# Norms of a two-layer decoder trunk: a projection tile ended in column halves, a first piece scaled from PSUM by two engines, half of the normalising on ScalarE, and transpose banks released at ScalarE's read

## The chip, the cores and the metric

The kernel runs on one core of a Trainium2 chip. The metric is the device time of the program in microseconds (us); lower is better.

## The reference

The reference computes two layers over one sequence of 256 tokens with 1024 channels, all in float32. Layer 0 mixes tokens by native sparse attention (NSA), layer 1 by multi-head latent attention (MLA); a dense SwiGLU FFN (hidden size 2816) follows each. Every sub-layer normalises its input, modulates it by a shift and a scale that are projections of a conditioning vector `c`, and adds its gated output to the residual stream:

```python
y = x * rsqrt(mean(x**2, axis=-1) + 1e-6) * gain       # RMS norm
h = y * (1 + scale) + shift                            # adaLN; shift, scale, gate from silu(c) @ ada_w
x = x + gate * sub_layer(h)                            # NSA, FFN, MLA, FFN in turn
```

## The kernel before, in words

Tokens lie in two tiles (t = 0, 1) of 128 partitions; channels are cut into KD = 8 blocks of 128 (k). Every float32 product is done in three fp32r matmuls: an operand is split into a high part and the rest (`w_hi`, `w_lo`; `st_hi`, `st_lo`), and high x high, high x low and low x high are added up (`three`, L1783 to L1785). The tokens are the stationary operand, the weights the moving one, up to 512 columns.

Weights come through a ring. SP's queue loads them into `raw`; ScalarE copies a slot into `w_hi` (`high`, L757; `high_to(n)` does all slots below n that are not done yet) and VectorE subtracts into `w_lo` (`low`, `low_to`, L1102). A slot of the ring of four can be rewritten when TensorE has counted it in `slot_used`. Each engine's order is written out by hand, and a call of `high_to` or `low_to` in it says where the conversions go. The slots of a stage have names: OUT0 (8 slots, the NSA output projection), UP0, DOWN0 (first FFN), IN1 and INB1 (4 slots each, MLA input projection), OUT1, UP1, DOWN1.

There are four norms, called 0 to 3 here: 0 at the start, 1 before the first FFN, 2 before the MLA projection, 3 before the second FFN. A norm goes through all engines:

- VectorE adds the gated projection to x in four parts (`update_x`, L1229 and L1237), two column halves n times two token tiles; TensorE ends the last unit's tile 0 ahead of tile 1, so that tile 0 can be added early (`last_unit`, L1811, for the output projections; `feed_forward` has the same for its own end).
- ScalarE squares each part as it is ready and sums the squares (`squares_of_x`, L775). `before_norm` puts the conversions of the next weight slots around that.
- VectorE adds the sums, computes the roots in ten small instructions (`reciprocal_roots`) and scales x into `scratch` in four parts (`normalise_x`, L1142); the first two release TensorE.
- TensorE transposes blocks of `scratch` into the two banks `tp` (L1808), in five pieces of 1, 1, 2, 2 and 2 blocks (`PIECES`). ScalarE applies scale and shift into `tfull` (L794) and rounds that to `st_hi` (L797), and VectorE takes the rest into `st_lo` (L1153, `scaled_low`), which releases the bank and the products of the piece.
- While it waits, TensorE runs dummy matmuls (L1856): 21 behind the projection and 5 behind the transposes of the first two pieces (`norm_start`; one dummy is two records). Then, ahead of the products of piece m, it waits for the piece and transposes piece m + 2 (`st_wait`).

Norm 0 has four pieces of two blocks (`FIRST_PIECES`), whose scale and shift come piece by piece from the first projections of `c`; weights and projections still arrive by DMA there. `ada_sum` (L1186) adds up the other projections of `c` on VectorE, from a ring that POOL's queue fills; `reduce_row` (L1959) sums a gate row over the partitions on TensorE, and VectorE copies it out (`ada_row`, L1209 and L1210).

## Time and profile before

| | us |
|---|---|
| median of 3 runs | 739.67 (738.63 to 740.7) |
| profiled execution | 739.5 (its span; the page gives no other time for it) |
| TensorE busy | 701.4 |
| VectorE busy | 530.6 |
| ScalarE busy | 373.5 |
| POOL busy | 89.6 |

The profile is of one execution. Times in its rows count from the start of the span. A matmul's row is longer than its share of TensorE, because matmuls overlap; the share is the distance from one start to the next. "Idle before" is the time for which an engine stood ahead of an instruction, with what ended it.

### The profile page before, as it was taken

The numbers are of one execution on the slowest core, as the hardware profiler recorded it, in microseconds if no ns is written. First come the engines' busy times: TensorE is split into PE (matmuls) and PEld (weight loads), VectorE is DVE, ScalarE is ACT, GpSimd is POOL, SyncE is SP. The second block draws the span as 40 slices with busy tenths as digits, with TensorE's granted clock in tenths as the row PEclk, the third lists the DMA queues.
The fourth block names the chain that finished last, engine by engine and source line by source line (L and its number), as shares of the span: only waits on it lengthen the run. The fifth ranks groups of instructions, "written<-read, shape, count | busy, mean of one in ns | idle before, by whom it ended". The sixth has DMA issues, their size and how long they took to land. (4 is left out here: it accounts for less than half of the span.)

```text
span 739.5 us, 10775 instructions
## 1 busy us (share of the span) xinstructions
PE 701.4 (95%) x3903; PEld 576.6 (78%) x3903; DVE 530.6 (72%) x998; ACT 373.5 (51%) x696; POOL 89.6 (12%) x175
## 2 busy tenths in 40 slices
PE   3799999998999999999999999889999999999997
PEld 2577778787878888878878887768888888878886
DVE  2346697999788889888786578978668754555544
ACT  2345566577437454444433379677565444444341
POOL 8020212000020111221211100600001000000000
PEclk9999999999999999999999999999999999999999
DMA  8997996032156999997788382601538766554621
GB/s 289 351 367 193 378 362 217 1 115 86 57 201 215 349 325 341 329 336 283 271 332 298 100 220 65 227 1 58 171 93 281 229 188 202 173 171 170 200 85 57
DMA packets 93742, 155.09 MB, mean 210 GB/s; under 512 B 5979, under 2 KB 68064, under 8 KB 93696
## 3 DMA queue, kind: packets, MB, share of 16 engines
q1 hardware_dynamic: 80768, 111.24, 45.6%
q0 software_dynamic: 12928, 43.24, 17.3%
q8 instruction: 28, 0.46, 0.2%
q14 instruction: 18, 0.15, 0.1%
HBM read 151.32 MB, written 1.05 MB: 206 GB/s over the span
## 5 line engine op out<-in xcount | busy, mean ns | idle before, releaser
L757 ACT ACTIVATE w_hi<-raw 128x1024 fp32r<-128x1024 f32 (+3 forms) x198 | 201.5, 1025 | 261.7 <-PE lin L1785 237.9
L1102 DVE TENSOR_TENSOR w_lo<-raw,w_hi 128x1024 fp32r<-128x1024 f32 (+3 forms) x198 | 233.3, 1186 | 117.9 <-ACT w_hi L757 117.5
L1783 PE MATMUL lin<-w_hi,st_hi 128*128 128x512 f32 (+2 forms) x568 | 226.3, 398 | 2.4 <-DVE w_lo L1102 2.0
L1785 PE MATMUL lin<-w_hi,st_lo 128*128 128x512 f32 (+2 forms) x568 | 219.2, 386 | 0.0
L1784 PE MATMUL lin<-w_lo,st_hi 128*128 128x512 f32 (+2 forms) x568 | 218.7, 385 | 0.0
L1783 PEld LDWEIGHTS lin<-w_hi,st_hi 128*128 128x128 f32 x568 | 107.3, 189 | 28.3 <-issue 6.2
L1785 PEld LDWEIGHTS lin<-w_hi,st_lo 128*128 128x128 f32 x568 | 107.3, 189 | 21.2
L1784 PEld LDWEIGHTS lin<-w_lo,st_hi 128*128 128x128 f32 x568 | 107.5, 189 | 19.4 <-issue 0.7
L613 POOL DMA_DIRECT2D ada_ring<-in_ada_w_dram x80 | 42.7, 534 | 378.6 <-DVE acc L1186 293.6
L1186 DVE SCALAR_TENSOR_TENSOR acc<-ada_ring,cond_b,acc 128x1024 f32<-128x1024 f32 x64 | 81.9, 1280 | 3.0 <-DMA ada_ring<-in_ada_w_dram 2.8
L1783 PE MATMUL lin<-w_hi,hid_hi 128*128 128x512 f32 x176 | 70.1, 398 | 0.0
L1785 PE MATMUL lin<-w_hi,hid_lo 128*128 128x512 f32 x176 | 69.0, 392 | 0.0
L1784 PE MATMUL lin<-w_lo,hid_hi 128*128 128x512 f32 x176 | 68.5, 389 | 0.0
L1785 PEld LDWEIGHTS lin<-w_hi,hid_lo 128*128 128x128 f32 x176 | 33.0, 188 | 7.7
L1784 PEld LDWEIGHTS lin<-w_lo,hid_hi 128*128 128x128 f32 x176 | 33.1, 188 | 7.3 <-issue 0.2
L1783 PEld LDWEIGHTS lin<-w_hi,hid_hi 128*128 128x128 f32 x176 | 33.1, 188 | 6.8 <-issue 0.2
L829 ACT ACTIVATE z<-z,nmax 128x128 f32<-128x128 f32 x64 | 28.4, 445 | 14.3 <-DVE nmax L1260 14.3
L794 ACT ACTIVATE tfull<-tp,ada_cols,scale_cols 128x256 f32<-128x256 f32 x32 | 16.6, 559 | 14.8 <-DVE scale_cols L1332 6.5
L1153 DVE TENSOR_TENSOR st_lo<-tfull,st_hi 128x512 fp32r<-128x512 f32 (+1 forms) x22 | 13.4, 607 | 12.8 <-ACT st_hi L797 12.6
L775 ACT ACTIVATE scratch<-x 128x512 f32<-128x512 f32 x16 | 10.0, 626 | 23.8 <-DVE x L1237 20.5
L1808 PE MATMUL tp<-ident,scratch 128*128 128x128 f32 x65 | 11.7, 307 | 9.5 <-DVE st_lo L1153 6.7
L1808 PE MATMUL tp<-ident,z 128*128 128x128 f32 x96 | 16.4, 281 | 3.4 <-ACT prob_t L837 3.4
(259 smaller groups left out, 853.0 us busy)
## 6 DMA issues: line engine op xcount, KB each, us to landing
raw<-in_ffn_w_in_dram SPq DMA_DIRECT2D x88, 512.0 KB, 5.2
ada_ring<-in_ada_w_dram POOLq DMA_DIRECT2D x80, 512.0 KB, 6.1
raw<-in_ffn_w_out_dram SPq DMA_DIRECT2D x22, 1024.0 KB, 5.3
raw<-in_nsa_w_in_dram SPq DMA_DIRECT2D x10, 1024.0 KB, 12.5
ada_first<-in_ada_w_dram SPq DMA_DIRECT2D x8, 1024.0 KB, 13.0
raw<-in_nsa_cmp_w_dram SPq DMA_DIRECT2D x4, 1024.0 KB, 8.5
raw<-in_nsa_w_out_dram SPq DMA_DIRECT2D x4, 1024.0 KB, 9.5
raw<-in_mla_w_out_dram SPq DMA_DIRECT2D x4, 1024.0 KB, 5.1
```

The lines of the kernel that those rows point to most:

```text
L613: pool.dma_start(ada_ring[:, n % ARING, :], ada_source(a)).then_inc(ada_landed[n % ARING], 16)
L757: nc.scalar.activation(part_of(w_hi, s), raw_part(s), ACT.Copy).then_inc(hi_ready, 1)
L775: nc.scalar.activation(scratch[:, (2 * n + t) * 512:(2 * n + t + 1) * 512], x[:, t, 512 * n:512 * n + 512], ACT.Square, accum_out=stat[:, ...
L794: ins = nc.scalar.activation(dst, src, ACT.Identity, scale=scale[:, k:k + 1], bias=shift[:, k:k + 1])
L829: e = nc.scalar.activation(prob_b[:, n % 3, c0:c0 + w], prob_b[:, n % 3, c0:c0 + w], ACT.Exp, bias=nmax[:, n % 4, t:t + 1], scale=-1.0, ac ...
L1102: nc.vector.tensor_tensor(part_of(w_lo, s), raw_part(s), part_of(w_hi, s).bitcast(F32), ALU.subtract).then_inc(lo_ready, 1)
L1153: nc.vector.tensor_tensor(st_lo[:, k0:k0 + nk, :], tfull[:, m % 2, 0:nk * S].rearrange("p (k s) -> p k s", k=nk), st_hi[:, k0:k0 + nk, :]. ...
L1186: nc.vector.scalar_tensor_tensor(total, ada_ring[:, n % ARING, :], cond_b[:, kt, 0:1], total, ALU.mult, ALU.add).then_inc(acc_summed, 1)
L1783: nc.tensor.matmul(bank, a_h, w_h, start=first, stop=False)
L1784: nc.tensor.matmul(bank, a_h, w_l, start=False, stop=False)
L1785: return nc.tensor.matmul(bank, a_l, w_h, start=False, stop=last)
L1808: ins = nc.tensor.transpose(tp[batch % 2][0:rows, n * P:(n + 1) * P], src, ident[:])
```

## The change

- The last tile of the two output projections (n = 1, t = 1) is computed in two column halves of 256 (`TAIL`). The left half goes into its old bank, the right half into the transpose bank that the next norm uses first. The right half's passes come last; the left half counts in `part_done` and is added to x on its own, so `update_x` has five parts there.
- ScalarE squares x in three instructions instead of four: tile 0 whole, tile 1 up to the cut, and the rest (cut at 768 columns, at norm 2 at 512).
- VectorE normalises columns 0 to 511 only; ScalarE does columns 512 to 1023 (`normalise_back`) once the roots are ready (`rooted`), and TensorE waits for them (`xn_back`) ahead of block 4.
- At norms 1 to 3 the first block is transposed twice, into both banks. From one ScalarE writes `st_hi` straight, with scale and shift; from the other VectorE computes the full value into `tfull` and then subtracts.
- For the other pieces a bank is free for the next transposes when ScalarE has read it (`tokens_scaled`), no longer when VectorE has finished the piece; and TensorE transposes piece m + 2 before it waits for piece m.
- The gate row of norm 1 is copied out by ScalarE. VectorE does the weight slots OUT0+7 to OUT0+9 earlier, and its last `ada_sum` for that row behind slot OUT0+7.
- At norm 2 the conversions of weight slots around the norm are placed anew: `high_to(s + 2)` behind the squares, where `high_to(s + 2)` and `high_to(s + 4)` stood, and VectorE's subtractions one piece later each.

```diff
+TAIL = 256
+RESID = (5, 4, 5, 4)
+RESID_BEFORE = (0, 5, 9, 14)
...
+TOKEN_RELEASE = ("high", "read", "scaled", "scaled", "scaled", "scaled")
...
-            def squares_of_x(k, n, tiles=range(T)):
-                for t in tiles:
+            def squares_of_x(k):
+                cut = D // 2 if k == 2 else D - TAIL
+                for part, (t, c0, c1) in enumerate(((0, 0, D), (1, 0, cut), (1, cut, D))):
                     if k == 0:
                         act.wait_ge(x_in_done, 16)
                     else:
-                        act.wait_ge(resid, 4 * (k - 1) + 2 * n + t + 1)
-                    nc.scalar.activation(scratch[:, (2 * n + t) * 512:(2 * n + t + 1) * 512],
-                                         x[:, t, 512 * n:512 * n + 512], ACT.Square,
-                                         accum_out=stat[:, 0, 2 * n + t:2 * n + t + 1]).then_inc(squares, 1)
+                        act.wait_ge(resid, RESID_BEFORE[k - 1] + (3, RESID[k - 1] - 1, RESID[k - 1])[part])
+                    nc.scalar.activation(scratch[:, t * D + c0:t * D + c1], x[:, t, c0:c1], ACT.Square,
+                                         accum_out=stat[:, 0, part:part + 1]).then_inc(squares, 1)
+            def normalise_back(k):
+                act.wait_ge(rooted, k + 1)
+                for t in range(T):
+                    back = scratch[:, t * D + D // 2:(t + 1) * D]
+                    ins = nc.scalar.activation(back, x[:, t, D // 2:D], ACT.Copy, scale=stat[:, 3, t:t + 1])
+                ins.then_inc(xn_back, 1)
             def scaled_high(batch, k0, nk, scale, shift=None):
...
-                link(ins)
+                ins.then_inc(tokens_scaled, 1)
+                act.wait_ge(tokens_scaled, count_before(TP_EMPTIED, batch + 1, "scaled"))
                 nc.scalar.activation(st_hi[:, k0:k0 + nk, :], tfull[:, parity, 0:nk * S].rearrange(
                     "p (k s) -> p k s", k=nk), ACT.Copy).then_inc(st_high, 1)
@@ -801,8 +811,15 @@
                 act.wait_ge(scales_ready, norm)
                 for m, (k0, nk) in enumerate(PIECES):
-                    scaled_high(batch0 + m, k0, nk, scale_cols[:, norm, k0:k0 + nk],
-                                ada_cols[:, shift_seg, k0:k0 + nk])
+                    if m == 0:
+                        scaled_count[0] += 1
+                        act.wait_ge(tp_filled, batch0 + 1)
+                        nc.scalar.activation(st_hi[:, k0, :], tp[batch0 % 2][:, 0:S], ACT.Identity,
+                                             scale=scale_cols[:, norm, k0:k0 + 1],
+                                             bias=ada_cols[:, shift_seg, k0:k0 + 1]).then_inc(st_high, 1)
+                    else:
+                        scaled_high(batch0 + m + 1, k0, nk, scale_cols[:, norm, k0:k0 + nk],
+                                    ada_cols[:, shift_seg, k0:k0 + nk])
...
                 if not column_halves:
                     high_to(s + 2)
-                squares_of_x(k, 0)
-                squares_of_x(k, 1, [0])
-                high_to(s + 2)
-                squares_of_x(k, 1, [1])
-                high_to(s + 4)
+                if k == 1:
+                    act.wait_ge(ada_red, ada_at(2))
+                    nc.scalar.activation(gate_rows[:, 0, 0:512], sc[0][:], ACT.Copy)
+                    nc.scalar.activation(gate_rows[:, 0, 512:D], sc[1][:], ACT.Copy).then_inc(ada_out, 1)
+                squares_of_x(k)
+                high_to(s + (2 if column_halves else 4))
+                normalise_back(k)
...
             before_norm(DOWN0 + FK, 2, True)
+            high_to(DOWN0 + FK + 2)
             modulated(2, T_H1, 6)
...
-            def normalise_x():
-                counts["squares"] += 2 * T
-                dve.wait_ge(squares, counts["squares"])
-                link(nc.vector.tensor_tensor(stat[:, 0, 0:T], stat[:, 0, 0:T], stat[:, 0, T:2 * T], ALU.add))
-                reciprocal_roots(T, [(T, D)])
-                for n in range(2):
-                    for t in range(T):
-                        ins = nc.vector.tensor_scalar(
-                            scratch[:, t * D + 512 * n:t * D + 512 * n + 512], x[:, t, 512 * n:512 * n + 512],
-                            stat[:, 3, t:t + 1], None, ALU.mult)
-                    ins.then_inc(xn_ready, 1)
+                return nc.vector.scalar_tensor_tensor(stat[:, out, first:first + n], a, 1.5 * c, y, ALU.add, ALU.mult)
+            def normalise_x(k):
+                dve.wait_ge(squares, 3 * (k + 1))
+                link(nc.vector.tensor_tensor(stat[:, 0, 1:T], stat[:, 0, 1:T], stat[:, 0, T:T + 1], ALU.add))
+                reciprocal_roots(T, [(T, D)]).then_inc(rooted, 1)
+                dve.wait_ge(rooted, k + 1)
+                for t in range(T):
+                    ins = nc.vector.tensor_scalar(scratch[:, t * D:t * D + D // 2], x[:, t, 0:D // 2],
+                                                  stat[:, 3, t:t + 1], None, ALU.mult)
+                ins.then_inc(xn_ready, 1)
...
-            def modulated(s):
-                low_to(s + 2)
+            def direct_low(norm, shift_seg, batch, k0):
+                m = counts["scaled"]
+                counts["scaled"] += 1
+                counts["st"] += 1
+                full = tfull[:, m % 2, 0:S]
+                dve.wait_ge(tp_filled, batch + 1)
+                nc.vector.tensor_scalar(full, tp[batch % 2][:, 0:S], scale_cols[:, norm, k0:k0 + 1],
+                                        ada_cols[:, shift_seg, k0:k0 + 1], ALU.mult, ALU.add).then_inc(tokens_read, 1)
+                dve.wait_ge(tokens_read, count_before(TP_EMPTIED, batch + 1, "read"))
+                dve.wait_ge(st_high, counts["st"])
+                nc.vector.tensor_tensor(st_lo[:, k0, :], full, st_hi[:, k0, :].bitcast(F32),
+                                        ALU.subtract).then_inc(st_ready, 1)
+            def modulated(norm, batch0, shift_seg, s, first=2):
+                low_to(s + first)
                 for m, (k0, nk) in enumerate(PIECES):
-                    scaled_low(k0, nk)
-                    if 1 <= m < 3:
-                        low_to(s + 2 + m)
+                    if m == 0:
+                        direct_low(norm, shift_seg, batch0 + 1, k0)
+                    else:
+                        scaled_low(k0, nk)
+                    if 1 <= m < 4:
+                        low_to(s + min(first + m, 4))
...
-            def update_x(unit, row, n, done, first_tile=None):
-                for t in range(T):
-                    if t == 0 and first_tile is not None:
-                        dve.wait_ge(part_done, first_tile)
-                    else:
-                        dve.wait_ge(*done)
-                    tmp = scratch[:, (2 * n + t) * 512:(2 * n + t + 1) * 512]
-                    ins = nc.vector.tensor_tensor(tmp, lin[2 * (unit % 2) + t][:],
-                                                  gate_rows[:, row, 512 * n:512 * n + 512], ALU.mult)
-                    if t == T - 1:
+            def update_x(unit, row, n, done, first_tile=None, next_batch=None):
+                banks = lin[2 * (unit % 2)], lin[2 * (unit % 2) + 1]
+                parts = [(banks[0], 0, 0, 512), (banks[1], 1, 0, 512)]
+                waits = [done if first_tile is None else (part_done, first_tile), done]
+                if next_batch is not None:
+                    parts[1:] = [(banks[1], 1, 0, TAIL), (tp[next_batch % 2], 1, TAIL, 512)]
+                    waits[1:] = [(part_done, first_tile + 1), done]
+                for (bank, t, c0, c1), wait in zip(parts, waits):
+                    dve.wait_ge(*wait)
+                    tmp = scratch[:, (2 * n + t) * 512 + c0:(2 * n + t) * 512 + c1]
+                    ins = nc.vector.tensor_tensor(tmp, bank[:, 0:c1 - c0],
+                                                  gate_rows[:, row, 512 * n + c0:512 * n + c1], ALU.mult)
+                    if t == T - 1 and c1 == 512:
                         ins.then_inc(unit_empty_dve, 1)
                         dve.wait_ge(unit_empty_dve, count_before(UNIT_EMPTIED, unit + 1, "dve"))
                     else:
                         link(ins)
-                    xs = x[:, t, 512 * n:512 * n + 512]
+                    xs = x[:, t, 512 * n + c0:512 * n + c1]
                     nc.vector.tensor_tensor(xs, xs, tmp, ALU.add).then_inc(resid, 1)
...
-            for last, n in ((5, 2), (6, 2), (7, 1), (8, 0)):
+            for last, n in ((5, 2), (6, 2), (8, 1)):
                 low_to(OUT0 + last)
+                if n == 1:
+                    modulation(1, 4)
                 ada_sum(n)
-            modulation(1, 4)
-            low_to(OUT0 + 9)
-            ada_row(2, 0)
+            low_to(OUT0 + 10)
             dve.wait_ge(ada_out, ada_at(2))
             update_x(U_OUT0, 0, 0, (slot_used, OUT0 + 4))
-            update_x(U_OUT0 + 1, 0, 1, (slot_used, OUT0 + 8), 1)
-            normalise_x()
-            modulated(UP0)
+            update_x(U_OUT0 + 1, 0, 1, (slot_used, OUT0 + 8), 1, T_HF0)
+            normalise_x(1)
+            modulated(1, T_HF0, 3, UP0)
...
-            update_x(U_DOWN0, 1, 0, (part_done, 2))
-            update_x(U_DOWN0 + 1, 1, 1, (slot_used, DOWN0 + FK), 3)
-            low_to(DOWN0 + FK + 1)
-            normalise_x()
-            modulated(IN1)
+            update_x(U_DOWN0, 1, 0, (part_done, 3))
+            update_x(U_DOWN0 + 1, 1, 1, (slot_used, DOWN0 + FK), 4)
+            normalise_x(2)
+            modulated(2, T_H1, 6, IN1, 1)
...
-                empty = {"act": tp_empty_act, "dve": tp_empty_dve, "st": st_ready}[who]
+                if who in ("st", "high"):
+                    return {"st": st_ready, "high": st_high}[who], stationary_number(batch) + 1
+                empty = {"act": tp_empty_act, "dve": tp_empty_dve, "scaled": tokens_scaled,
+                         "read": tokens_read}[who]
                 return empty, count_before(TP_EMPTIED, batch + 1, who)
+            def stationary_done(batch):
+                pe.wait_ge(st_ready, stationary_number(batch) + 1)
...
-            def last_unit(unit, s0, row_done=lambda: None):
+            def last_unit(unit, s0, next_batch, row_done=lambda: None):
                 wait_unit(unit)
-                for tiles, slots in ((range(T), (0, 1)), ((0,), (2, 3)), ((1,), (2, 3))):
+                pe.wait_ge(*emptied(next_batch - 2))
+                whole = (lin[2 * (unit % 2)], 0, 0, 512)
+                left = (lin[2 * (unit % 2) + 1], 1, 0, TAIL)
+                right = (tp[next_batch % 2], 1, TAIL, 512)
+                for parts, slots in (((whole, left, right), (0, 1)), ((whole,), (2, 3)), ((left,), (2, 3)),
+                                     ((right,), (2, 3))):
                     for q in slots:
                         s = s0 + q
                         pe.wait_ge(lo_ready, s + 1)
                         for j, k in enumerate(FOUR[q]):
-                            for t in tiles:
+                            for bank, t, c0, c1 in parts:
                                 ah, al = stationary(k)[t]
-                                ins = three(lin[2 * (unit % 2) + t][:], ah, al,
-                                            w_hi[:, s % RING, 512 * j:512 * j + 512],
-                                            w_lo[:, s % RING, 512 * j:512 * j + 512], k == 0, k == KD - 1)
-                        if tiles != (0,):
+                                ins = three(bank[:, 0:c1 - c0], ah, al,
+                                            w_hi[:, s % RING, 512 * j + c0:512 * j + c1],
+                                            w_lo[:, s % RING, 512 * j + c0:512 * j + c1], k == 0, k == KD - 1)
+                        if right in parts:
                             ins.then_inc(slot_used, 1)
                         if s == s0 + 1:
                             row_done()
-                    if tiles == (0,):
+                    if right not in parts:
                         ins.then_inc(part_done, 1)
...
-                if k0 in (0, KD // 2):
+                if k0 == 0:
                     next_tokens()
-                transposes(batch0 + m, [scratch[:, t * D + k * P:t * D + (k + 1) * P]
-                                        for k in range(k0, k0 + nk) for t in range(T)])
+                elif k0 == KD // 2:
+                    pe.wait_ge(xn_back, (T_H0, T_HF0, T_H1, T_HF1).index(batch0) + 1)
+                for batch in token_batches(batch0, m):
+                    transposes(batch, [scratch[:, t * D + k * P:t * D + (k + 1) * P]
+                                       for k in range(k0, k0 + nk) for t in range(T)])
+            def token_batches(batch0, m):
+                if batch0 not in (T_HF0, T_H1, T_HF1):
+                    return [batch0 + m]
+                return [batch0, batch0 + 1] if m == 0 else [batch0 + m + 1]
...
-                            pe.wait_ge(st_ready, stationary_number(batch0) + m + 1)
                             if m + 2 < len(PIECES):
                                 batch(batch0, m + 2)
+                            stationary_done(token_batches(batch0, m)[0])
...
-                pe.wait_ge(st_ready, stationary_number(T_H0) + q + 1)
                 if q + 2 < BLOCKS:
                     x_batch(T_H0, q + 2)
+                stationary_done(T_H0 + q)
```

## Rows read from the trace of the kernel before

**Rows 1.** The page: busy us (share) xinstructions; a group: xcount, busy us, mean ns, idle before.

```profile
PE 701.4 (95%) x3903; PEld 576.6 (78%) x3903; DVE 530.6 (72%) x998; ACT 373.5 (51%) x696; POOL 89.6 (12%) x175
...
L1783 PEld LDWEIGHTS lin<-w_hi,st_hi 128*128 128x128 f32 x568 | 107.3, 189 | 28.3 <-issue 6.2
```

**Rows 2.** Timeline of norm 1: start us, us, engine, line, tiles, shapes, xcount, [idle before <-releaser].

```profile
206.05 1.28 DVE L1186 SCALAR_TENSOR_TENSOR acc<-ada_ring,cond_b,acc 128x1024 f32<-128x1024 f32 x1 [1.92 <-DMA ada_ring<-in_ada_w_dram]
...
207.39 1.99 PE L1959 MATMUL sc<-acc,ones 128*128 128x512 f32 x4 [0.21 <-DVE acc L1186]
...
210.41 0.68 DVE L1209 COPY gate_rows<-sc 128x512 f32<-128x512 f32 x1
...
211.72 0.69 DVE L1229 TENSOR_TENSOR scratch<-lin,gate_rows 128x512 f32<-128x512 f32 x1
...
214.70 4.85 PE L1856 MATMUL sc<-ident,ones 128*128 128x128 f32 x42
...
216.43 0.69 DVE L1237 TENSOR_TENSOR x<-x,scratch 128x512 f32<-128x512 f32 x1
...
221.03 0.66 PE L1808 MATMUL tp<-ident,scratch 128*128 128x128 f32 x4 [1.48 <-DVE scratch L1142]
...
221.56 0.56 ACT L794 ACTIVATE tfull<-tp,ada_cols,scale_cols 128x256 f32<-128x256 f32 x1 [1.78 <-issue]
...
223.88 0.47 PE L1783 MATMUL lin<-w_hi,st_hi 128*128 128x512 f32 x1
```

**Rows 3.** Timeline of the last matmuls before norm 3, and of norm 3.

```profile
533.48 0.39 PE L1783 MATMUL lin<-w_hi,st_hi 128*128 128x512 f32 x1
...
538.69 0.39 PE L1785 MATMUL lin<-w_hi,st_lo 128*128 128x512 f32 x1
...
539.12 0.69 DVE L1229 TENSOR_TENSOR scratch<-lin,gate_rows 128x512 f32<-128x512 f32 x1 [1.30 <-PE lin L1785]
...
544.45 0.66 PE L1808 MATMUL tp<-ident,scratch 128*128 128x128 f32 x4 [0.68 <-DVE scratch L1142]
...
547.08 0.48 PE L1783 MATMUL lin<-w_hi,st_hi 128*128 128x512 f32 x1
```

**Rows 4.** Timeline of TensorE in a unit of the compression with 256 columns.

```profile
97.37 0.28 PE L1783 MATMUL lin<-w_hi,a_hi 128*128 128x256 f32 x1
...
98.32 0.28 PE L1785 MATMUL lin<-w_hi,a_lo 128*128 128x256 f32 x1
```

**Rows 5.** Timeline of norm 2 and the MLA projection behind it.

```profile
423.47 1.24 ACT L757 ACTIVATE w_hi<-raw 128x576 fp32r<-128x576 f32 x2
...
426.71 0.66 PE L1808 MATMUL tp<-ident,scratch 128*128 128x128 f32 x4 [0.67 <-DVE scratch L1142]
...
427.83 0.42 ACT L797 ACTIVATE st_hi<-tfull 128x256 fp32r<-128x256 f32 x1
...
428.28 0.42 DVE L1153 TENSOR_TENSOR st_lo<-tfull,st_hi 128x256 fp32r<-128x256 f32 x1 [0.17 <-ACT st_hi L797]
...
429.53 0.75 DVE L1102 TENSOR_TENSOR w_lo<-raw,w_hi 128x576 fp32r<-128x576 f32 x1
...
429.63 1.02 ACT L794 ACTIVATE tfull<-tp,ada_cols,scale_cols 128x256 f32<-128x256 f32 x2 [0.47 <-DVE st_lo L1153]
...
433.90 0.63 ACT L797 ACTIVATE st_hi<-tfull 128x512 fp32r<-128x512 f32 x1
...
434.24 0.29 PE L1783 MATMUL lin<-w_hi,st_hi 128*128 128x288 f32 x1
```

**Rows 6.** Timeline of norm 0, before the second pair of products.

```profile
35.57 0.69 DVE L1153 TENSOR_TENSOR st_lo<-tfull,st_hi 128x512 fp32r<-128x512 f32 x1 [0.34 <-ACT st_hi L797]
...
36.41 0.63 PE L1808 MATMUL tp<-ident,scratch 128*128 128x128 f32 x4 [2.35 <-DVE st_lo L1153]
```

**Rows 7.** Windows of TensorE behind norm 0: busy us, records, granted clock, DMA share, GB/s.

```profile
37.80:41.20 3.40, 3.40 (x10) 0.51 1.02 405
```

**Rows 8.** Windows of TensorE, the MLA stage: the same columns.

```profile
440.00:530.00 90.00, 82.15 (x510) 1.00 0.33 105
```

More of the change, by code:

```diff
@@ L117, in _batches @@
     return len(TP_EMPTIED) - n
-T_H0 = _batches(len(FIRST_PIECES), "st")
+T_H0 = _batches(len(FIRST_PIECES), "scaled")
 T_KVC = _batches(2, "act")
@@ L133 @@
 T_O0 = _batches(len(PIECES), "st")
-T_HF0 = _batches(len(PIECES), "st")
+T_HF0 = _batches(len(PIECES) + 1, *TOKEN_RELEASE)
 T_HID0 = _batches(FU, "st")
-T_H1 = _batches(len(PIECES), "st")
+T_H1 = _batches(len(PIECES) + 1, *TOKEN_RELEASE)
 LATENTS = ((3, 2), (0, 2), (2, 1))
-T_CQ = _batches(len(LATENTS), "st")
+T_CQ = _batches(len(LATENTS), "scaled")
 T_K1 = _batches(6, "act")
@@ L144 @@
 T_O1 = _batches(len(PIECES), "st")
-T_HF1 = _batches(len(PIECES), "st")
+T_HF1 = _batches(len(PIECES) + 1, *TOKEN_RELEASE)
 T_HID1 = _batches(FU, "st")
@@ L184, in stationary_number @@
 def stationary_number(batch):
-    return count_before(TP_EMPTIED, batch, "st")
+    return sum(o in ("st", "scaled", "high") for o in TP_EMPTIED[:batch])
 VEC_GAIN, VEC_LAT, VEC_PE, VEC_NSA, VEC_QK = 0, 32, 37, 69, 73
@@ L391, in trunk @@
         silu_ready = sem("silu_ready")
-        act_step = sem("act_step")
+        tokens_scaled = sem("tokens_scaled")
+        tokens_read = sem("tokens_read")
+        rooted = sem("rooted")
+        xn_back = sem("xn_back")
         dve_step = sem("dve_step")
@@ L739, in _ @@
         def _(act):
-            steps = [0]
             made = [0]
             scaled_count = [0]
-            def link(ins):
-                steps[0] += 1
-                ins.then_inc(act_step, 1)
-                act.wait_ge(act_step, steps[0])
             def high(s, i=None, landed_at=None):
@@ L878, in _ @@
                                  ACT.Silu).then_inc(cond_ready, 1)
-            squares_of_x(0, 0)
-            squares_of_x(0, 1)
+            squares_of_x(0)
+            normalise_back(0)
             for m, (k0, nk) in enumerate(FIRST_PIECES):
@@ L1333, in block_columns @@
                                         ALU.mult).then_inc(first_scaled, 1)
-            normalise_x()
+            normalise_x(0)
             block_rows(0)
@@ L1694, in _ @@
             dve.wait_ge(k_summed, 1)
-            reciprocal_roots(T * H, [(T * H, NOPE)])
+            link(reciprocal_roots(T * H, [(T * H, NOPE)]))
             low_to(QB1 + 6)
@@ L1762, in _ @@
             low_to(OUT1 + 10)
-            update_x(U_OUT1 + 1, 0, 1, (slot_used, OUT1 + 8), 4)
-            normalise_x()
-            modulated(UP1)
+            update_x(U_OUT1 + 1, 0, 1, (slot_used, OUT1 + 8), 5, T_HF1)
+            normalise_x(3)
+            modulated(3, T_HF1, 9, UP1)
             def last_sums(u):
@@ L1772, in _ @@
             low_to(END)
-            update_x(U_DOWN1, 1, 0, (part_done, 5))
-            update_x(U_DOWN1 + 1, 1, 1, (slot_used, END), 6)
+            update_x(U_DOWN1, 1, 0, (part_done, 7))
+            update_x(U_DOWN1 + 1, 1, 1, (slot_used, END), 8)
         @block.tensor
@@ L2373, in keys_turned @@
                 return among
-            pe.wait_ge(*emptied(T_CQ + 2))
+            stationary_done(T_CQ + 2)
             for u in range(2):
```

24 lines of the change are left out of this document (11 added, 13 removed).

## The prediction, made before the change was run

> **What bounds the kernel now.** The page comes first: TensorE is busy 701.4 of 739.5 us [rows 1], so the time is its matmul stream plus the places where that stream stops. The four norms are such places; call them 0 (start), 1 (before the first FFN), 2 (before the MLA projection) and 3 (before the second FFN). The timeline around norm 1 [rows 2] shows one: dummy matmuls start at 214.70, right behind the last product, and the FFN's first matmul starts at 223.88, 9.2 us later. Between them one chain runs over VectorE (update of x), ScalarE (squares), VectorE (sums, root, normalising), TensorE (transposes, from T0 = 221.03), ScalarE and VectorE (the first stationary piece). Norm 3 [rows 3] has the same shape, with T0 = 544.45. What the change moves at a norm moves everything behind it, since TensorE is full there. A measurement of this kernel can tell about 0.3% (2.2 us) from no change.
>
> **The split tile.** 24 matmuls of 512 columns become 48 of 256. A 512-wide one takes 0.227 us from start to start ((538.69-533.48)/23 steps) [rows 3], a 256-wide one 0.119 ((98.32-97.37)/8) [rows 4], so a pair costs 0.010 more: 0.24 us for each of the two tiles. A weight load's own row is 0.189 us long [rows 1], so at 256 columns the loads are still hidden. The Trainium skill, "TensorE: Matmul & The Clock Gate", section "Back-to-back issue gap", gives 81 ns at 128 columns and 131 ns at 512 for a sustained stream with weight loads; by it a pair of halves costs at least 162 ns against 131. With that +0.03 us for each pair the sum below would end 1.0 us higher. The measured spacing decides.
>
> **Norm 1.** Before, VectorE copies the gate row at 210.41 and updates x from 211.72 to 217.12, four parts of 1.35 us [rows 2]. The row's product, held by a VectorE sum, ends at 207.39+1.99 = 209.4; that sum waits for its DMA (1.92 idle before 206.05), so moving two weight subtractions ahead of it does not delay it. ScalarE then copies in two times 0.63 (its 512-wide row [rows 5]) and VectorE starts at 210.65, 1.07 earlier; the one more weight subtraction it now does before (1.2 us by the slope of its 256 and 512 rows, 0.42 and 0.69) fits into the wait. Behind ScalarE's copy only the squares queue. Three full parts and two halves of about 0.8 (two times 0.42, slightly overlapped) end at 216.3 instead of 217.1. ScalarE's squares become 1024, 768 and 256 wide (1.05, 0.84, 0.42 by the slope of 0.42 and 0.63 [rows 5]), the first from 214.7; the last starts at 216.6 and ends 0.77 earlier than before, so T0 = 220.26. The dummies end at 219.8 and do not bind.
>
> From T0 to the first matmul it was 2.85. The direct scaling makes the piece ready at T0 + 0.53 + 0.56 (ScalarE [rows 2]) + 0.42 + handovers = T0 + 1.8. But TensorE now does other things first, in its own order: it waits for ScalarE's read (T0 + 1.15), turns piece 1 (0.25), runs five dummies (ten records of 4.85/42 = 0.115 us [rows 2]), turns piece 2 (0.4): T0 + 2.95. The direct scaling is thus hidden behind the dummies and 0.10 is given back. Norm 1: **-0.67 us**.
>
> **Norm 3.** TensorE's last product ends 0.24 later, at 539.15. VectorE had waited for it (1.30 idle before 539.12 [rows 3]); now the left half is done by then, and the right half costs 0.84 instead of 1.42 behind a 0.20 handover: 540.2 against 540.5. The last square is 256 wide and saves 0.21 more. The chain would put T0 at 543.9, but the 42 dummy records now end at 539.15+4.85 = 544.0: -0.45. From T0 to the first matmul 2.63 becomes 2.95: +0.32. Norm 3: **-0.13 us**.
>
> **Norm 2.** Its last tile is not split, and T0 = 426.71 [rows 5] stays: the last square still has 512 columns and follows the same update. What changes is ScalarE's order. Before, the conversions of weight slots IN1+2 and IN1+3 ran at 423.47, ahead of the pieces. After, `before_norm` stops at s+2, the added `high_to(DOWN0 + FK + 2)` names the same two slots and does nothing, and the next call that converts is in `latents`, behind all five pieces. VectorE has the subtraction of IN1+2 ahead of piece 3, and TensorE needs both for k = 4. ScalarE, from T0: piece 0 at 0.53 to 1.09; piece 1, turned from 1.15, to 2.70; piece 2, turned from 2.58 behind the dummies, read to 4.3, written to 4.9 (1.02 + 0.63 for each large piece [rows 5]); piece 3 to 6.5; piece 4 to 8.1; slot IN1+2 (1.24/2) to 8.7. VectorE: slot (0.75) to 9.5, piece 3 (0.69) to 10.2. So k = 4 starts at T0 + 10.3, where it started at 434.24 = T0 + 7.53. TensorE stands from about T0 + 7.4. Norm 2: **+2.8 us** of waiting, with everything behind it (MLA projections, VectorE's angles, SP's next loads) later by the same.
>
> The clock goes with it. At norm 0 TensorE waited 2.35 us before 36.41 [rows 6], and the granted clock then fell to 0.51, the 1.2 GHz level, from 37.80 to 41.20, with 10 matmul records in 3.4 us [rows 7] where 3.4/0.227 = 15 fit: 1.1 to 1.7 us lost, between the records and half of 3.4. At norms 1 to 3 the waits are shorter and cut by dummies, and no fall follows. The new wait of 2.9 us has no dummies in it and is nearest to the 2.35 row, so I take a fall, **+1.4 us**; bounds 0 and 1.7.
>
> **Norm 0.** Transposes of pieces 2 and 3 now go when ScalarE has read the bank, ahead of the wait for the earlier piece. VectorE ends piece 1 at 35.57+0.69 = 36.26 [rows 6]; TensorE then starts the products at about 36.4 instead of 36.8: **-0.4 us**. The wait of 2.35 is cut in two by these transposes, which go when ScalarE's read ends, about 0.7 us (the 0.63 of its write) ahead of 35.57: some 0.8 us before them and 1.0 behind them. That is nearer to norm 1 (1.48 us before 221.03 [rows 2]), where the clock held, than to 2.35 in one piece; so I take the fall at 37.80 as avoided: **-1.5 us**, bounds 0 and -1.7. The halves that ScalarE normalises (two times 0.63) are needed two pieces later at every norm and cost nothing; without that cover they would cost up to 1.3 us each time. POOL's queue is not moved; SP gets one ring slot at norm 1 some 12 us earlier, which has nothing to shorten.
>
> **The sum:** -0.67 - 0.13 + 2.8 + 1.4 - 0.4 - 1.5 = +1.5 us on the profiled execution's 739.5, so 741.0; its runs have a median 0.17 above it, so **741.2 us**, 0.2% slower: within 0.3%.
>
> **The rivals.** (a) *Slower: the clock falls at norm 0 as well.* The two waits there lie close together, and the first grows if the work ahead of it is earlier too (piece 2's transposes also move up, by some 0.8 us), while the weights it waits for come by DMA and don't. If the clock falls as before, 1.5 comes back: 742.7, slower by 0.4%. It decides once the two waits together come over the 2.35 of before; then the stretch behind 36.4 again shows 0.5. Chance 0.27. (b) *The clock holds at norm 2.* Then 741.2-1.4 = 739.8, no change. For it: what comes before that wait is dense. Chance 0.2; with a fall at norm 0 at the same time it gives 741.3, and that is counted with the forecast. (c) *Faster: the stall is absorbed.* From 440 to 530 TensorE is busy 82.15 of 90 us [rows 8]; if the 4.2 us end in those 7.85 idle ones, 741.2-4.2 = 737.0. Against it: the engines that it waits for there are fed by the delayed projection. Chance 0.11. (d) *Weight loads show at 256 columns.* If half of the 0.189 us of a load showed, a pair would cost 0.1 more; norm 1's 24 pairs lie under VectorE, norm 3's do not: +2.4, 743.6. The measured 0.119 speaks against it; this is the side to which the page named above points. Chance 0.03. (e) *The change does not do what it says* for the first piece is no rival but part of the sum: the dummies hide it.
>
> **How the numbers follow.** Forecast 0.39 (741.2, with single terms off by 0.3 each: 740.3 to 742.2), (a) 0.27, (b) 0.2, (c) 0.11, (d) 0.03. Slower than 741.9: (a), (d) and a quarter of the forecast, 0.40. Faster than 737.4: (c) with a little of (b), 0.12. Within: 0.48. The range goes from 738.8, where (b) meets a larger gain at norms 1 and 3, to 743.4, where (a) meets a full 1.7 at norm 2.
>
> **What would show it.** Right: in the timeline behind norm 2 the conversion of two 576-wide slots follows the last piece on ScalarE, TensorE shows one wait of 2.5 to 3.2 us before a 288-wide matmul, released by VectorE's piece or slot, and the row of that stretch or the next shows a granted clock under 1; at norms 1 and 3 ten dummy records stand between the transposes of piece 1 and piece 2, and T0 to first matmul is 2.8 to 3.1. Wrong: no such wait (then the total goes toward 737), first matmuls at T0 + 2 (the dummies do not bind), 256-wide spacing over 0.13, or T0 at norm 1 not earlier.

## The result, and the profile after

| | before | after |
|---|---|---|
| median | 739.84 us (4 runs, 738.63 to 740.7) | 744.04 us (4 runs, 743.51 to 746.15) |
| profiled execution: span | 739.5 us | 744.4 us (own time 746.15) |

The changed kernel is slower by 0.49%: ratio 1.0049, interval 1.0032 to 1.0066. In a later set, beside E4, E7 and E8, it came to 1.0033 (1.0016 to 1.005). The forecast was 741.2 with 743.4 as the upper end, so the time lies outside the range, on the side of the forecast's sign but more than twice as far.

TensorE is busy 706.3 us by the page, where it was 701.4 in [rows 1].

A table of stages says where the span went. Each number is the distance in us between two rows of TensorE in the timeline of the profiled execution: L the start of the last matmul ahead of a norm, M the start of the 49th matmul behind its first transposes. Norm 2's order put back and the order alone are experiments E1 and E2, E7 has dummies in the wait, E4 has the order back and no second dummies (all below).

| stage | before | after | E2 | E1 | E7 | E4 |
|---|---|---|---|---|---|---|
| start to L of norm 1 | 214.5 | 216.1 | 214.7 | 212.6 | 214.5 | 214.6 |
| norm 1, L to M | 21.33 | 20.27 | 21.34 | 20.27 | 20.30 | 19.13 |
| first FFN | 185.15 | 185.16 | 185.15 | 185.16 | 185.16 | 185.16 |
| norm 2, L to M | 16.47 | 20.52 | 20.51 | 16.32 | 19.15 | 15.68 |
| MLA layer | 101.27 | 102.13 | 101.27 | 101.75 | 101.74 | 101.83 |
| norm 3, L to M | 20.32 | 19.73 | 20.30 | 19.73 | 19.74 | 18.60 |
| second FFN | 180.51 | 180.51 | 180.49 | 180.50 | 180.49 | 180.51 |

The two FFN stages agree to 0.02 us in six executions, so the difference sits in the norms, in the MLA layer by 0.5 to 0.9, and in the start, which differs from execution to execution by more than the change moves it (212.6 to 216.1 with the same code up to there).

**Norm 2** is the loss: 4.05 us. Its timeline (columns as in [rows 2]) has the wait where the prediction put it:

```profile
427.23 0.66 PE L1851 MATMUL tp<-ident,scratch 128*128 128x128 f32 x4 [0.67 <-DVE scratch L1161]
...
430.13 0.38 PE L1819 MATMUL lin<-w_hi,st_hi 128*128 128x288 f32 x1
...
434.45 0.29 PE L1821 MATMUL lin<-w_hi,st_lo 128*128 128x288 f32 x1
...
435.14 2.71 ACT L757 ACTIVATE w_hi<-raw 128x576 fp32r<-128x576 f32 x4
435.84 0.76 DVE L1122 TENSOR_TENSOR w_lo<-raw,w_hi 128x576 fp32r<-128x576 f32 x1 [3.02 <-ACT w_hi L757]
436.52 0.68 DVE L1171 TENSOR_TENSOR st_lo<-tfull,st_hi 128x512 fp32r<-128x512 f32 x1
...
437.35 0.37 PE L1819 MATMUL lin<-w_hi,st_hi 128*128 128x288 f32 x1 [2.61 <-DVE st_lo L1171]
```

ScalarE converts four slots at 435.14, behind the last piece; the first two are IN1+2 and IN1+3, which in [rows 5] were done at 423.47. VectorE's subtraction follows at 435.84, its piece at 436.52, and TensorE, done with k = 3 at 434.7, stands until 437.35 = T0 + 10.12. The first matmul is at T0 + 2.90.

TensorE's windows (columns as in [rows 7]) show the clock:

```profile
37.80:41.20 3.40, 3.40 (x21) 1.00 1.03 408
98.80:100.90 2.10, 0.17 (x6) 1.00 1.04 341
101.10:104.50 3.40, 3.40 (x16) 0.52 1.02 397
434.60:437.30 2.70, 0.14 (x2) 1.00 0.41 156
438.90:442.30 3.40, 3.40 (x16) 0.50 0.90 275
```

Behind the wait at 434.6 the granted clock is 0.50, the 1.2 GHz level, from 438.9 to 442.3. The fall at 37.8 of [rows 7] is not there, but another one is (0.52 from 101.1 to 104.5), behind an idle stretch that the profile of before does not have.

**Norm 0 and what follows.** The second pair's transposes now wait 0.61 and its products 0.73, in the place of 2.35 in one piece [rows 6]:

```profile
34.99 0.66 PE L1851 MATMUL tp<-ident,scratch 128*128 128x128 f32 x4 [0.61 <-ACT tfull L803]
36.38 0.50 PE L1819 MATMUL lin<-w_hi,st_hi 128*128 128x512 f32 x1 [0.73 <-DVE st_lo L1171]
```

Before, the products came behind those transposes at 36.79:

```profile
36.79 0.47 PE L1783 MATMUL lin<-w_hi,st_hi 128*128 128x512 f32 x1
```

Now they start at 36.38, 0.4 earlier, and with no fall behind them the lead is 1.84 us at 92.33 (94.17 before). Eight microseconds later it is gone: TensorE waits for a chunk of the projections of `c` that POOL's queue asked for at 93.30.

```profile
93.30 0.56 POOL L620 DMA_DIRECT2D ada_ring<-in_ada_w_dram  x1 [3.31 <-PE sc L1964]
...
100.87 1.06 PE L1964 MATMUL sc<-ada_ring,cond_b 128*32 128x256 f32 x8 [1.93 <-DMA ada_ring<-in_ada_w_dram]
```

**Norm 1**, from the row's product to the dummies, and from the transposes to the first product:

```profile
208.82 1.88 PE L2015 MATMUL sc<-acc,ones 128*128 128x512 f32 x4
...
210.74 0.60 ACT L936 ACTIVATE gate_rows<-sc 128x512 f32<-128x512 f32 x1 [0.66 <-PE sc L2015]
...
211.86 0.69 DVE L1268 TENSOR_TENSOR scratch<-lin,gate_rows 128x512 f32<-128x512 f32 x1 [0.52 <-ACT gate_rows L937]
...
213.30 0.28 PE L1819 MATMUL lin<-w_hi,st_hi 128*128 128x256 f32 x1
...
216.05 0.28 PE L1821 MATMUL tp<-w_hi,st_lo 128*128 128x256 f32 x1
...
216.17 4.85 PE L1904 MATMUL sc<-ident,ones 128*128 128x128 f32 x42
```

```profile
221.48 0.66 PE L1851 MATMUL tp<-ident,scratch 128*128 128x128 f32 x4 [0.46 <-DVE scratch L1161]
222.02 0.56 ACT L817 ACTIVATE st_hi<-tp,ada_cols,scale_cols 128x256 fp32r<-128x256 f32 x1
...
222.64 0.44 PE L1851 MATMUL tp<-ident,scratch 128*128 128x128 f32 x2 [0.50 <-ACT st_hi L817]
222.76 0.42 DVE L1187 TENSOR_TENSOR st_lo<-tfull,st_hi 128x256 fp32r<-128x256 f32 x1
...
222.91 1.28 PE L1904 MATMUL sc<-ident,ones 128*128 128x128 f32 x10
...
224.03 0.60 PE L1851 MATMUL tp<-ident,scratch 128*128 128x128 f32 x4
...
224.38 0.48 PE L1819 MATMUL lin<-w_hi,st_hi 128*128 128x512 f32 x1
```

ScalarE's copy comes 0.04 behind the product, and VectorE starts the update at 211.86, 4.2 ahead of the last matmul (before it was 214.47 - 211.72 = 2.75). L to M is 1.06 shorter. But between the transposes of piece 1 (222.64) and piece 2 (224.03) stand the ten dummy records: the first piece is ready at 223.2, and the first matmul comes at 224.38 = T0 + 2.90. Norm 3 has the same 2.90.

### The profile page after: what moved, and what is told of

It is laid out like the page before. It is cut to its first block, busy times and chain, and to the rows that moved or that the text cites. A ratio compares the mean times of both kernels' runs of the same rounds, so it can differ in the third digit from the quotient of the medians.

```text
span 744.4 us, 10878 instructions
## 1 busy us (share of the span) xinstructions
PE 706.3 (95%) x3957; PEld 581.8 (78%) x3957; DVE 528.1 (71%) x995; ACT 377.4 (51%) x695; POOL 87.3 (12%) x175
## 4 chain that ended last, share of the span: by engine, by line
PE 80%; DVE 7%; ACT 5%; DMA 3%; SPq 2%; issue 2%; DVEq 0%; ACTq 0%
PE lin L1819 22%; PE lin L1821 21%; PE lin L1820 21%; PE tp L1851 4%; SPq L534 2%; DMA raw<-in_nsa_w_in_dram 2%; PE tp L2091 1%; PE sc L1964 1%; PE sc L1904 1%; DMA ada_ring<-in_ada_w_dram 1%; ACT z L846 1%; PE sc L2015 1%; PE sc L2006 1%; PE sc L2030 1%; PE lin L2056 1%
## 5 line engine op out<-in xcount | busy, mean ns | idle before, releaser
L1819 PE MATMUL lin<-w_hi,st_hi 128*128 128x512 f32 (+3 forms) x568 | 226.1, 398 | 6.2 <-DVE st_lo L1171 3.8
L1821 PE MATMUL lin<-w_hi,st_lo 128*128 128x512 f32 (+3 forms) x568 | 218.3, 384 | 0.0
L1820 PE MATMUL lin<-w_lo,st_hi 128*128 128x512 f32 (+3 forms) x568 | 217.9, 384 | 0.0
L776 ACT ACTIVATE scratch<-x 128x1024 f32<-128x1024 f32 (+3 forms) x12 | 9.2, 764 | 22.1 <-DVE x L1276 19.1
L803 ACT ACTIVATE tfull<-tp,ada_cols,scale_cols 128x256 f32<-128x256 f32 x29 | 14.9, 558 | 8.3 <-DVE scale_cols L1371 4.5
L1904 PE MATMUL sc<-ident,ones 128*128 128x128 f32 x156 | 18.4, 275 | 0.0
```

The costliest lines, as they stand in the source:

```text
L803: ins = nc.scalar.activation(dst, src, ACT.Identity, scale=scale[:, k:k + 1], bias=shift[:, k:k + 1])
L1819: nc.tensor.matmul(bank, a_h, w_h, start=first, stop=False)
L1820: nc.tensor.matmul(bank, a_h, w_l, start=False, stop=False)
L1821: return nc.tensor.matmul(bank, a_l, w_h, start=False, stop=last)
L1904: nc.tensor.matmul(bank[:, 0:P], ones[:], ident[:], start=True, stop=True)
```

## The experiments

The experiments ran in three sets (E1, E2, E3, E5; E4, E6, E7, E8; E9, E10). All ratios are against the kernel before in the same set, with intervals in brackets. Executions of one kernel were up to 9 us apart here, apart from one of E2's twelve, which took 3803 us. In the second set the 15 executions of before with a mean granted clock of 0.999 or more had a median of 740.3 us, the 17 others 742.8; therefore the stages above weigh more than a difference of medians under 1 us.

### E1: the order of norm 2 put back

```diff
-                high_to(s + (2 if column_halves else 4))
+                high_to(s + 4)
...
-            high_to(DOWN0 + FK + 2)
```

> The changed kernel (744.0) with only ScalarE's conversions of weight slots IN1+2 and IN1+3 put ahead of the pieces again at norm 2. Theory (the misplaced conversions make the whole loss): TensorE's wait ahead of k = 4 (2.6 us) and the clock fall behind it go, 2.8 + 1.4 us; 739.8, no row with a clock under 1 between 435 and 445. Rival 1 (VectorE's subtractions, still one piece later, hold k = 4 as well): 1 to 1.5 us of the wait stay, 741.2. Rival 2 (the loss is spread: halves, MLA stage, ScalarE's load): 742 or more.

Measured: 740.21 beside 742.08, ratio 0.9983 (0.9964 to 1.0002), against 1.0049 and 1.0033 with the order changed.

```profile
420.57 2.39 ACT L757 ACTIVATE w_hi<-raw 128x576 fp32r<-128x576 f32 x4
...
423.81 0.66 PE L1850 MATMUL tp<-ident,scratch 128*128 128x128 f32 x4 [0.66 <-DVE scratch L1160]
```

```profile
438.90:442.30 3.40, 3.40 (x23) 1.00 0.45 165
```

The four conversions run at 420.57, ahead of the pieces; TensorE has no wait marked between its first product (T0 + 2.90) and M, which is at T0 + 10.57, and the clock stays at 1.00 (last row, TensorE's windows; 1.00 from 434 to 438 too). L to M is 16.32, 4.2 less than after. VectorE's subtractions, one piece later, hold nothing up: rival 1 falls, and so does rival 2.

### E2: the kernel before with that order alone

```diff
                 squares_of_x(k, 1, [1])
-                high_to(s + 4)
+                if not column_halves:
+                    high_to(s + 4)
...
-                    if 1 <= m < 3:
-                        low_to(s + 2 + m)
+                    if 1 <= m < 4:
+                        low_to(s + min(first + m, 4))
...
-            low_to(DOWN0 + FK + 1)
...
-            modulated(IN1)
+            modulated(IN1, 1)
```

> The kernel before (739.8) with only the changed order of the weight slots at norm 2 (ScalarE's conversions of IN1+2 and IN1+3 behind the pieces, VectorE's subtractions one piece later). Theory: the wait and the clock fall come with this edit alone, +4.2: 744.0, with a TensorE wait of 2.5 to 3 us ahead of a 288-wide matmul near 436 and a granted clock of 0.5 behind it. Rival (the clock fall needs the rest of the change): +2.8, 742.6. Rival (spread loss): under 741.5.

Measured: 745.28 beside 742.08, 1.0042 (1.0023 to 1.0061). The wait ahead of k = 4 and a fall from 437.9 came with this edit; norm 2 takes 20.51, as in the changed kernel, and every other stage is that of before. The windows show 0.65 from 438.9, where the fall covers a part of the window:

```profile
436.90 0.37 PE L1783 MATMUL lin<-w_hi,st_hi 128*128 128x288 f32 x1 [2.23 <-DVE st_lo L1154]
```

```profile
438.90:442.30 3.40, 3.40 (x18) 0.65 0.96 309
```

So the order alone makes norm 2's loss, from both sides. The windows of the same execution carry a second finding, since up to norm 2 this is the kernel before:

```profile
37.80:41.20 3.40, 3.40 (x21) 1.00 1.03 407
98.80:100.90 2.10, 0.54 (x5) 1.00 1.08 399
```

Here the old norm 0 was followed by no fall, and the wait of 1.7 us for a chunk near 99 is there in the old code.

### E3: norm 0's transposes held back again

```diff
-                if q + 2 < BLOCKS:
-                    x_batch(T_H0, q + 2)
                 stationary_done(T_H0 + q)
+                if q + 2 < BLOCKS:
+                    x_batch(T_H0, q + 2)
```

> The changed kernel (744.0) with one thing undone at norm 0: TensorE waits for piece q again before it transposes piece q + 2. Theory (the 1.9 us won at norm 0 run into the weights and projections of c that arrive by DMA, full until about 105 us): the time stays within 0.5 of 744.0, the wait of 1.9 us for ada_ring at 100.9 is gone, the wait of about 2.3 us ahead of the second pair of transposes is back. Rival (the gain at norm 0 is carried to the end): 1.9 slower, 745.9, more where the clock falls at 37.8 again.

Measured: 744.81, 1.0041 (1.0024 to 1.0058), between the changed kernel's 1.0049 and 1.0033. As expected, no loss of 1.9 us shows; but the sets differ and the uncertainty of the comparison is some 1.8 us, so that a part of the 1.9 is not excluded. In its profile TensorE waited 3.33 us at norm 0, longer than expected, and the clock fell at 37.2; the wait for a chunk near 101 was 0.8, where none was expected. L of norm 1 is at 216.0 all the same, as in the changed kernel's profile (216.1).

```profile
36.71 0.68 PE L1851 MATMUL tp<-ident,scratch 128*128 128x128 f32 x4 [3.33 <-DVE st_lo L1171]
```

Behind norm 2's wait (2.62 us here) its clock stayed up:

```profile
438.90:442.30 3.40, 3.40 (x24) 1.00 0.93 281
```

### E5 and E7: dummies in the wait of norm 2

```diff
+                    if unit == U_IN1 and q == 2:
+                        idle_into(sc[1], 11)
                     pe.wait_ge(lo_ready, s + 1)
```

> The changed kernel (744.0) with 11 dummy matmuls (22 records, 2.5 us) put into TensorE's wait ahead of k = 4 at norm 2; nothing else. Theory (the fall of the clock follows the bare wait): k = 4 still starts near T0 + 10.1, but the clock stays at 1.0 behind it: 742.6. Rival (the clock falls whether TensorE is kept busy there or not, or the fall costs nothing): 744.0.

E5 had them one step further on, behind the wait for the weight slot. It missed its aim: the dummies started when the slot was ready (434.11) and pushed k = 4 back to T0 + 11.91, 1.8 us later; 746.14, 1.0061 (1.0038 to 1.0083). E7 is the diff above.

> The changed kernel with 11 dummy matmuls (22 records, 2.5 us) at norm 2 ahead of TensorE's wait for weight slot IN1+2, where the one of e5 came behind it. Theory (clock falls behind the bare wait): the first matmul of k = 4 stays at T0 + 10.1 (within 0.3), the clock holds, and the time is 1.4 us under the changed kernel's beside it. Rival (the wait costs only itself): same time as the changed kernel's, within 0.5.

> The changed kernel itself, unedited, beside the next three on one chip, since chips and executions differ by as much as 2 us here. Theory: 4.2 us above the kernel before of the same chip (ratio 1.0055); executions that share the granted clock 1.0 outside norm 2 lie closer together than all of them.

Measured: E7 743.22, 1.0019 (1.0 to 1.0037); the changed kernel beside it (E6) 744.7, 1.0033, under the 1.0055 expected, which lies outside its interval. That is 1.5 us for the dummies in the medians; the intervals overlap, so it is the stage that shows it.

```profile
433.08 2.62 PE L1906 MATMUL sc<-ident,ones 128*128 128x128 f32 x22
...
435.86 0.37 PE L1819 MATMUL lin<-w_hi,st_hi 128*128 128x288 f32 x1 [0.17 <-DVE st_lo L1171]
```

```profile
438.90:442.30 3.40, 3.40 (x22) 1.00 0.97 338
```

k = 4 starts at T0 + 10.13, as late as before the edit, the clock stays at 1.00, and L to M is 1.4 shorter than after (19.15 against 20.52). The fall costs 1.4 us and the wait 2.8 (19.15 - 16.32). The bare wait doesn't bring the fall in every execution: E3 has the same wait (2.62 us idle, 2.61 after) and 19.13, with no fall.

### E4: without the second dummies

On top of E1, `IDLE_SECOND` is 0 instead of 5.

> The changed kernel with the order of norm 2 put back (as e1) and without the five dummies behind the transposes of the second piece at norms 1 to 3. Theory (the dummies, then ScalarE's read of piece 1, stand between T0 and the first matmul): T0 to first matmul 2.55 instead of 2.90 at each of the three norms, 1.0 less than e1, so 2.3 us under the kernel before. Rival (the clock falls without them): a granted clock under 1 within 5 us behind a norm, 1.4 us for each, at or above the kernel before.

Measured: 736.7 beside 741.61, 0.9946 (0.9924 to 0.9968), about twice what was expected, and no fall behind a norm in its profile.

```profile
220.00 0.66 PE L1850 MATMUL tp<-ident,scratch 128*128 128x128 f32 x4 [0.45 <-DVE scratch L1160]
...
220.70 0.55 DVE L1182 TENSOR_SCALAR tfull<-tp,scale_cols,ada_cols 128x256 f32<-128x256 f32 x1 [0.75 <-PE tp L1850]
...
221.16 0.88 PE L1850 MATMUL tp<-ident,scratch 128*128 128x128 f32 x6 [0.50 <-ACT st_hi L817]
221.28 0.42 DVE L1186 TENSOR_TENSOR st_lo<-tfull,st_hi 128x256 fp32r<-128x256 f32 x1
...
221.79 0.47 PE L1818 MATMUL lin<-w_hi,st_hi 128*128 128x512 f32 x1
```

The expectation had piece 2's transposes wait for ScalarE's read of piece 1. They need the bank that VectorE's direct scaling reads (220.70), so they go in one group with piece 1's, at 221.16, and the first matmul follows the direct piece at T0 + 1.78. The gain over E1 is 1.14, 0.64 and 1.13 at the three norms.

### E9: the kernel before without the second dummies

> The kernel before with one edit, no dummies behind the transposes of the second piece at norms 1 to 3. Theory (there the two-step scaling of the first piece sets the first matmul, and the dummies lie under it; only with the direct scaling do they stand in the way): T0 to first matmul stays within 0.2 of 2.85, 2.63 and 2.64, same time as before, or slower where the clock falls. Rival (the dummies cost 1.1 at each norm in either kernel, and the direct scaling is worth nothing): 3.3 under the kernel before.

Measured: 744.48 beside 741.81, 1.0032 (1.0007 to 1.0056).

```profile
220.37 0.66 PE L1808 MATMUL tp<-ident,scratch 128*128 128x128 f32 x4 [1.48 <-DVE scratch L1142]
...
222.83 0.63 PE L1808 MATMUL tp<-ident,scratch 128*128 128x128 f32 x4 [1.81 <-DVE st_lo L1153]
...
223.21 0.47 PE L1783 MATMUL lin<-w_hi,st_hi 128*128 128x512 f32 x1
```

T0 to first matmul is 2.84, as with dummies: the bank and the piece come through the two-step scaling, and TensorE stands bare for 1.81 us. Norm 2 lost 0.8 to a clock fall at 429.1. The rival is refuted: without the dummies this kernel is not faster. So the dummies cost nothing before the change and 1.1 after it (0.6 at norm 2), and they earned their place only in the old order.

### E8: the first piece's products ahead of piece 2

On top of E4. `late` is true at norms 1 to 3, and the products' loop now asks for each token tile t:

```diff
...
-                            if m + 2 < len(PIECES):
+                            if t == (1 if late else 0) and m + 2 < len(PIECES):
                                 batch(batch0, m + 2)
-                            stationary_done(token_batches(batch0, m)[0])
+                            if t == 0:
+                                stationary_done(token_batches(batch0, m)[0])
...
```

> As e4, and at norms 1 to 3 TensorE takes the first piece's products for token tile 0 as soon as they are ready, and turns piece m + 2 between token tile 0 and 1 of piece m. Theory (the direct scaling has the piece ready at T0 + 1.7 and only TensorE's order hides that): first matmul at T0 + 1.8, and ScalarE's chain lets 1.0 of it stand at norms 1 and 3 and 0.5 at norm 2, 2.5 under e1, 3.8 under the kernel before. Rival (ScalarE's chain over the later pieces bounds the norm anyway): the first matmul is early, a wait for piece 2 takes the gain back, same as e4.

Measured: 739.42, 0.9976 (0.9959 to 0.9993): not told apart from E1 (0.9983), and 2.7 above E4. The first matmul is early (T0 + 1.84), and then ScalarE's later pieces are late. E8's ScalarE at norm 1:

```profile
218.85 0.66 PE L1850 MATMUL tp<-ident,scratch 128*128 128x128 f32 x4 [0.48 <-DVE scratch L1160]
...
220.69 0.47 PE L1818 MATMUL lin<-w_hi,st_hi 128*128 128x512 f32 x1 [0.25 <-DVE st_lo L1186]
...
223.15 0.63 ACT L807 ACTIVATE st_hi<-tfull 128x512 fp32r<-128x512 f32 x1
...
224.98 0.63 ACT L807 ACTIVATE st_hi<-tfull 128x512 fp32r<-128x512 f32 x1
...
227.12 0.63 ACT L807 ACTIVATE st_hi<-tfull 128x512 fp32r<-128x512 f32 x1
```

and E4's, where T0 is 220.00:

```profile
223.59 0.63 ACT L807 ACTIVATE st_hi<-tfull 128x512 fp32r<-128x512 f32 x1
...
225.17 0.63 ACT L807 ACTIVATE st_hi<-tfull 128x512 fp32r<-128x512 f32 x1
...
226.77 0.63 ACT L807 ACTIVATE st_hi<-tfull 128x512 fp32r<-128x512 f32 x1
```

Pieces 2, 3 and 4 are rounded at T0 + 4.30, 6.13 and 8.27 in E8, at T0 + 3.59, 5.17 and 6.77 in E4. The rival had the mechanism: what is turned late is scaled late. It expected the time of E4, and the loss is larger: L to M is 20.00 instead of 19.13.

### E10: one chunk moved

On top of E4:

```diff
-            compress(0, U_CMPK, CMPK0, None, EACH)
+            compress(0, U_CMPK, CMPK0, None, (0, 1, 2))
...
-            compress(1, U_CMPV, CMPV0, keys_of_hidden)
+            compress(1, U_CMPV, CMPV0, keys_of_hidden, (0,))
```

> As e4, with one of TensorE's 16 products from the ring of projections of c (the fourth in the first compression unit, which waited 1.7 us for its DMA at 98.8) moved behind the first slot of the second compression unit. Theory (that one DMA is late because its ring slot was freed late): the wait is gone, nothing takes its place, 1 us under e4 in the median. Rival (the DMA queues are full there, so the next weights or the next chunk come late instead): a wait of the same size for raw or ada_ring between 99 and 106, same time as e4.

Measured: 736.24 beside 741.81, 0.9919 (0.9897 to 0.9942), the fastest kernel of the study; the interval overlaps E4's, so the step from E4 is not settled.

```profile
37.80:41.20 3.40, 3.40 (x10) 0.50 1.03 403
98.80:100.90 2.10, 2.10 (x21) 1.00 1.02 370
```

TensorE is busy throughout the stretch from 98.8. But in this execution the clock fell at 37.8, so it came to that stretch as late as the kernel before, which had no wait there either: the profile doesn't show that the wait would have come. What it does show is that the new order of norm 0 doesn't exclude the fall: the first wait was 1.98 us there, with 0.73 behind it, which is the case of rival (a).

## Why the prediction was wrong

The step that failed is norm 0's -0.4 - 1.5 = -1.9 us, which the sum carries to the end. Ahead of norm 1 hardly anything of it is left: L is at 214.5 in the median of seven profiles with the new order of norm 0 (after, E1, E4 to E8; 212.6 to 216.1) and at 214.5 in the median of three with the old one (before, E2, E9; 213.8 to 214.7). E2's profile, without the fall behind norm 0, comes to L no earlier (214.7) than that of before with it (214.5). The split tile takes some 0.47 of the new figure (norm 1 below), so some 0.4 of the 1.9 may remain, inside the spread. The other terms of the sum came out within 0.15 us of what was predicted.

- **Norm 0's clock fall (-1.5).** The profiled execution of before has the fall, and a forecast for the median credited the change with it. Of the four profiles with the old order two have it (before, E3) and two don't (E2, E9); of the eight with the new one only E10 has it. So the credit holds for some executions; for how many the profiles are too few to say. The -0.4 was measured (36.38 against 36.79).
- **The base.** The step "the sum is 741.0 on the profiled execution's 739.5, its runs have a median 0.17 above it" set a span beside times. Wherever span and time of one execution are both shown, the time is about 1.8 higher (746.15 and 744.4; 738.14 and 736.4), so that execution took some 741.3, an estimate. That is 1.5 above the median of the four runs beside the result; on it the sum of +1.5 gives 742.8. But the medians of before in the later sets are 741.6 to 742.1, so it stays open whether the profiled execution was a slow one or those four were fast ones.
- **"POOL's queue is not moved"**, and with it the tacit step that a lead at norm 0 lasts. The DMA queues run at a share near 1 around it, in [rows 7] as in the windows after. POOL's request for the chunk moved with the lead, from 95.13 to 93.30, but the chunk landed 7.53 us behind the request after and 5.24 before. TensorE comes to it 5.6 us behind the request, so after it stood there for 1.93, with a fall of the clock behind it. In E1, with the same code up to there, the chunk asked for at 93.41 landed in 5.14 and the lead stayed; E2, with the old norm 0, had 7.25 and waited too. The lead is therefore kept or lost by a landing time that differs between executions (waits of 0 to 1.9 us near 99); why it differs is not shown. From the chunk at 92.33 to norm 1's dummies it takes 123.8 us after, 120.5 before (94.17 to 214.70), 120.3 in E1, which has no wait there. Rival (a)'s second fall came, but at another place; at norm 0 itself E10 has it.
- **Norm 2 (+2.8, +1.4)** was right: 2.8 and 1.4, k = 4 at T0 + 10.12 against a predicted 10.3. Rival (b), that the clock holds, happened in one of the four profiles with the bare wait (E3; after, E2 and E6 have the fall). Rival (c) fell: the MLA layer gave nothing back (101.27 in E2, as before).
- **Norm 1 (-0.67) and norm 3 (-0.13)** were right: L to M is 1.06 and 0.59 shorter, and the split tile, which lies ahead of L, makes the stage before it 0.47 longer (MLA layer of E1 against before): -0.59 and -0.12. Of the 0.47 some 0.36 is there when the dummies start, where the prediction had 0.24; the rest is that L is now the start of a half. T0 to first matmul was predicted as 2.95 and measured as 2.90; that the dummies hide the direct scaling is shown by E4 and E9 together.
- **Rival (d), weight loads at 256 columns.** The halves run at (216.05-213.30)/23 = 0.120 us from start to start, so the 0.119 of [rows 4] holds, and a pair costs 0.013 more than one of 512, not 0.03: the measurement decides against the figures quoted from the Trainium skill ("TensorE: Matmul & The Clock Gate", section "Back-to-back issue gap").

Summed without norm 0: -0.59 - 0.12 + 4.05 = +3.3 us (norm 2's 4.2 against E1 is 4.05 against before). The two sets measured 0.49% and 0.33%, that is 3.6 and 2.4 us. What norm 0 and the wait near 99 add to it differs from execution to execution; how much of the 1.9 a median keeps stays open.

## What to carry to other kernels

Ask which executions a profile stands for before a stall in it is credited: one that holds a stall which others of the same kernel don't have promises a gain that the median doesn't get. A lead ahead of a stretch fed by DMA lasts only if the data land in time: here they took 5.1 to 7.5 us, and 5.6 were free. And when a chain is shortened, look for fillers (dummies, conversions) that were sized to the old chain: the direct scaling brought nothing until five dummies went, and then the kernel was 0.5% faster than before, where the change as made was 0.3 to 0.5% slower.

## What the runs showed of the hardware

- The same bare wait of TensorE was followed by a fall to 1.2 GHz in one execution and not in another: 2.61 us with a fall after the change, 2.62 without in E3. Where it was isolated (E7) the fall cost 1.4 us, and with dummies in the wait the clock stayed at 1.00.
- From issue to landing the same chunk took 5.14 us in E1, 6.48 in E5 and 7.53 after, with the same code up to there. That made a wait of 0, 0.9 or 1.9 us, while the two FFN stages repeated within 0.02 us.
